# Hybrid decoder layer on eight cores: score sums by TensorE, row maxima ahead of a weight split, and three steps moved near the end

## The chip, the cores and the metric

The kernel runs on the 8 cores of one Trainium2 chip, two dies of four cores. Each core computes one block of 128 tokens of the output. The metric is device microseconds of the slowest core. Three runs of the kernel before took 388.01, 402.11 and 386.9 us; the median is 388.01 us.

## The reference

One decoder layer, with 1024 tokens, width 1024 and one batch. After an RMS norm that is modulated by a conditioning vector, one wide projection feeds two branches:

```
aq, ak, av, az, mq, mk, mv, mo, mz, mi, mf, ga, gm = split(h @ w_in)
att = sliding_window_attention(rope(aq), rope(ak), av, sinks)      # window 128
y_att = (att * silu(az)) @ w_att_branch
hm = mlstm_chunkwise(silu(conv(mq)), silu(conv(mk)) / 16, mv, mi, logsigmoid(mf))
hm = rmsnorm_per_head(hm) * m_norm_w * sigmoid(mo)
y_m = (hm * silu(mz)) @ w_m_branch
x = rmsnorm(x + gate * ((sigmoid(ga) * y_att + sigmoid(gm) * y_m) @ w_out))
```

The matrix memory (mLSTM) divides each token's numerator by max(|sum of its decayed scores|, exp(-m)). That sum over all keys, here called nq, is one of the things that the change computes in another way. m is a running maximum over the gate rows.

## The kernel before

Every core has the whole sequence up to its own block, in 8 blocks of 128 tokens, the own block last. Weights come as chunks of 1024 x 512 in four quarters of 512 KB each; SyncE's queue loads them in the order of the list CHUNKS (k0, mq0, mq1, k1, adag, kv, aq0, aq1, az0, az1, mo0, ...) into a ring of 8 slots, and each load waits until the unit that had the slot before has been used. Float32 precision is kept by splitting: ScalarE copies a raw quarter into its high half (`split_high`, line 395), VectorE subtracts that from the raw (`split_low`, line 401), and TensorE makes three passes, high by high, low by high and high by low (`passes`, lines 482 to 484). So each quarter goes through DMA, ScalarE, VectorE and TensorE, and each engine works through its instructions strictly in the order in which they are written out; that hand-written order is what the change edits.

The stages in order, with the names that the prediction uses:

- *k0 and the gate rows.* The norm, the modulation, half of the mLSTM keys, and the gate columns. The query projection is done in four tiles (`query_tiles`, line 558: mq00, mq01, mq10, mq11); `query_in` on ScalarE takes a tile out of its PSUM banks and frees them, `convolve_query` on VectorE filters it.
- *k1.* VectorE brings the row maxima (row_t, m_row, m_top, m_first) to one number per head; TensorE multiplies m_first by a one (row_m, line 734) and then starts key tile 4 (key4) in the banks 2 and 3 that the third query tile (mq10) had. After the first half of key4 come g_col (line 740) and m_bc, which need row_em from VectorE, and the second half.
- *Scores.* `key_query` (line 592) makes the scores of a head against all keys, `decay_scores` weighs them (at_f), `sum_scores` sums them over the eight blocks with a reduction on VectorE (line 1497), and the split makes at_hi and at_lo. Beside this GpSimd forms the residual gate (`gate_sums`, lines 1237 to 1243) out of the chunk adag; a quarter of kv is loaded into the slot of a quarter of adag when that quarter's gate sum is done.
- *kv, aq, az.* kvo and kvp are the projection kv of the own block and the block before. When kvp is done, SyncE starts loading x a second time (x2), interleaved with az0, az1 and mo0. kt, qt are transposes of the rotated keys and queries. TensorE sums nq over partitions with a matmul by ones (line 774), ScalarE copies it (nq_bc, line 1074), TensorE transposes that (nqc, line 785), VectorE turns it into the denominator h_rec. `scores` (line 604) are the attention scores, `weighted_x` (u0 to u7) the decayed scores times x. Chunk mo0 follows u0, then pt0 (transposed probabilities, line 615) and mo1.
- *The end.* mv0 and mv1 make the mLSTM output of two heads each. `square_head` sums squares, `head_out` scales, TensorE transposes the result (hmt0, hmt1, line 661), `hm_high` and `hm_low` split it, and the branch product wm0, wm1 is taken in halves (`branch_part`), with gm1 in two parts between. The gate is broadcast over the partitions by a float32 matmul by ones (line 846), `merge` joins the branches, mt0 and mt1 are transposes, wo0 and wo1 the output product.

Of the kernel before, what the change touches and what calls it, by code (L numbers as in the profile page):

```python
# [7 lines left out]
F32 = mybir.dt.float32  # L8
# [7 lines left out]
P = 128  # L16
# [9 lines left out]
MH = 4  # L26
# [139 lines left out]
def build(nc, x, weights, ada, vec_pack, row_pack, selectors, w_gates, positions, sinks, inv_freq, b_gate, final_w, out):  # L166
    with ExitStack() as ctx:
        def sem(name):
            return ctx.enter_context(nc.semaphore(name))
# [4 lines left out]
        def place(name, shape, dt, offset):  # L174
            return nc.alloc_sbuf_tensor_at(name, shape, dt, offset=base + offset)
# [98 lines left out]
        nq_sum = place("nq_sum", [P, MH, P], F32, mo_mz_at)  # L274
# [55 lines left out]
        def bank(b):  # L330
            return pp[:, b, :]

        def wide(name):
# [33 lines left out]
        x2_hi_made, x2_ready, nq_summed, nq_copied, u_shifted, u_made, u_hi_made, u_ready = (  # L367
            sem(n) for n in ("x2_hi_made", "x2_ready", "nq_summed", "nq_copied", "u_shifted", "u_made", "u_hi_made", "u_ready"))
# [16 lines left out]
        def emptied(eng, name):  # L385

            for b in BANKS[name]:
                if BANK_USE[name, b]:
                    eng.wait_ge(bank_free[b], BANK_USE[name, b])
# [88 lines left out]
        def _(pe):  # L478
# [7 lines left out]
            def filled(ins, name, n=0):  # L486
                ins.then_inc(bank_full[BANKS[name][n]], 1)
# [90 lines left out]
            def own_chunk(name, chunk=None):  # L578
                token_chunk(name, chunk or name, lambda k: ho_hi[:, k, :], lambda k: ho_lo[:, k, :])
# [48 lines left out]

            def weighted_x(d):

                name = f"u{d}"
                emptied(pe, name)
                for n in range(NB):
                    if d == 0:
                        pe.wait_ge(at_ready, 2 * MH)
                        pe.wait_ge(x2_ready, n + 1)
                    ins = passes(bank(BANKS[name][0]), (x2_hi[:, d, n, :], x2_lo[:, d, n, :]), (at_hi[:, n, :], at_lo[:, n, :]),
                                 n == 0, n == NB - 1)
                filled(ins, name)
# [132 lines left out]
            emptied(pe, "nq")  # L772
            pe.wait_ge(nq_summed, MH)
            filled(pe.matmul(bank(BANKS["nq"][0]), ones[:, :], nq_sum[:, :, :].rearrange("p h c -> p (h c)"), start=True, stop=True), "nq")
# [6 lines left out]
            own_chunk("az0")  # L781
            emptied(pe, "nqc")
# [4 lines left out]
            pe.wait_ge(qk_turned, 3)  # L787
            scores(0)
            own_chunk("az1")
            weighted_x(0)  # L790
# [46 lines left out]
            turn_tiles("hmt0", h_out, 0)  # L837
            gm1_part(0)
# [4 lines left out]
            emptied(pe, "gate")  # L843
            pe.wait_ge(gate_stepped, UNITS * GATE_STEPS)
            for half in range(2):
                filled(pe.matmul(bank(BANKS["gate"][half]), ones[:, :], gate_acc[:, half * HALF:(half + 1) * HALF], start=True, stop=True), "gate", half)
# [15 lines left out]
        def _(act):  # L862
# [117 lines left out]
            split_high(act, "k1")  # L980
            key_out(2)
            query_in(2)
            query_in(3)
# [3 lines left out]
            act.activation(ho_lo[:, :, :], ht_lo[:, :, OWN * P:].bitcast(F32), ACT.Copy).then_inc(ho_made, 1)  # L987
            act.wait_ge(q_conv, 3 * KT)
# [84 lines left out]
            full(act, "nq")  # L1073
            act.activation(nq_bc[:, :, :].rearrange("p h c -> p (h c)"), bank(BANKS["nq"][0]), ACT.Copy).then_inc(nq_copied, 1)
            release("nq", nq_copied, 1)
# [7 lines left out]
            for n in range(3, NB):  # L1083
                x_high(n)
            for n in range(2):
                token_out(f"az{n}", half_of(att, n), ACT.Silu, az_made)
                release(f"az{n}", az_made, n + 1)
# [79 lines left out]
            split_high(act, "wm0", (0, 1))  # L1167
            square_head(2)
            square_head(3)
            hm_high(0)  # L1170
# [109 lines left out]
        def _(dve):  # L1280
# [144 lines left out]
            for part in range(2):  # L1425
# [32 lines left out]
            split_low(dve, "k1")  # L1458

# [7 lines left out]
                                     op0=ALU.mult, op1=ALU.max).then_inc(row_dve, 1)  # L1467
            convolve_query(0)
# [25 lines left out]
            def sum_scores(h):  # L1494

                dve.wait_ge(at_made, 2 * h + 2)
                dve.tensor_reduce(nq_sum[:, h, :], at_f[:, :, h * P:(h + 1) * P].rearrange("p n c -> p c n"), AX.X, ALU.add).then_inc(nq_summed, 1)

            def score_low(h, half):
                dve.wait_ge(at_hi_made, 2 * h + half + 1)  # L1500
                dve.wait_ge(nq_summed, h + 1)
                n = slice(4 * half, 4 * half + 4)
                t = slice(h * P, (h + 1) * P)
                dve.tensor_tensor(at_lo[:, n, t], at_f[:, n, t], at_hi[:, n, t].bitcast(F32), ALU.subtract).then_inc(at_ready, 1)
# [24 lines left out]
            sum_scores(0)  # L1529
# [5 lines left out]
            sum_scores(1)  # L1535
# [6 lines left out]
            sum_scores(2)  # L1542
# [40 lines left out]
            sum_scores(3)  # L1583
# [75 lines left out]

            full(dve, "nqc")  # L1660
# [9 lines left out]

            for n in range(3, NB):
                x_low(n)
            softmax(0)
            split_low(dve, "mo0")
# [106 lines left out]
            split_low(dve, "wm0", (0, 1))  # L1781
            hm_low(0)
            head_out(1)
# [123 lines left out]
```

## Time and profile before

The profile is of one execution that took 391.08 us; its slowest core, core 7, spans 389.3 us, so 1.8 us lie around the span. That execution is 3.07 us above the median of the three runs.

| | |
|---|---|
| three runs | 386.9, 388.01, 402.11 us |
| profiled execution, span of core 7 | 391.08 us, 389.3 us |
| spans of cores 0 to 7 | 386.1, 380.8, 387.2, 385.6, 384.0, 379.7, 381.2, 389.3 us |
| busy on core 7 | PE 349.0 us (90%), VectorE 285.3 (73%), ScalarE 249.6 (64%), GpSimd 56.0 (14%) |
| chain that ended last | PE 60%, DMA 11%, issue 11%, VectorE 7%, SyncE's queue 7%, ScalarE 2% |

A row of the timeline gives the start in us from the span's start, the duration, the engine, the line, the operation with its tiles and sizes, and in square brackets how long the engine had been idle before it and what ended that. PEclk is the clock granted to TensorE as a share of full speed: 1.00 is the level of 2.4 GHz, 0.50 that of 1.2 GHz. Matmuls overlap in the records: their pace is the distance of their starts.

### The profile page before, as it was taken

How to read it: one execution, taken by the hardware profiler on the slowest of the kernel's cores; microseconds unless marked ns; L12 is line 12 of the kernel's file. 1: busy time of each engine (PE TensorE's matmuls, PEld its weight loads, DVE VectorE, ACT ScalarE, POOL GpSimd, SP SyncE). 2: the span in 40 equal slices, each digit the busy share in tenths (PEclk: the TensorE clock that was granted, in tenths of full speed). 3: DMA queues.
4: the chain of work that ended last, by engine and by line, in shares of the span. 5: the costliest groups of instructions: out<-in, count | busy, mean ns of one | idle time of the engine just before them, and what ended most of it. 6: DMA issues, size and time to landing. Idle time of an engine off the chain costs nothing.

```text
span 389.3 us, 5049 instructions; the slowest of 8 cores (379.7 to 389.3 us)
## 1 busy us (share of the span) xinstructions
PE 349.0 (90%) x1848; PEld 287.2 (74%) x1848; DVE 285.3 (73%) x424; ACT 249.6 (64%) x365; POOL 56.0 (14%) x64
## 2 busy tenths in 40 slices
PE   0879799999959999999888969999999999969993
PEld 0667577779948888878666748888888888957682
DVE  0665977846389988699997987457497777675875
ACT  3865565246375556987557997687797756763742
POOL 3410000300002799910000000000000000110000
PEclk9999999999969999999999969999999999997998
DMA  7999943007794101175999978154549885697801
GB/s 187 324 336 335 343 138 108 2 0 217 215 262 173 48 8 54 56 247 166 272 295 293 300 264 262 55 170 162 178 145 303 293 267 218 183 320 214 310 2 54
DMA packets 28146, 75.70 MB, mean 194 GB/s; under 512 B 2901, under 2 KB 11093, under 8 KB 26586
## 3 DMA queue, kind: packets, MB, share of 16 engines
q1 hardware_dynamic: 27834, 74.85, 60.0%
q10 hardware_dynamic: 288, 0.52, 0.4%
q8 instruction: 15, 0.25, 0.2%
q14 instruction: 9, 0.07, 0.1%
HBM read 74.84 MB, written 0.52 MB: 194 GB/s over the span
## 4 chain that ended last, share of the span: by engine, by line
PE 60%; DMA 11%; issue 11%; DVE 7%; SPq 7%; ACT 2%; POOL 0%; POOLq 0%; ACTq 0%; DVEq 0%
PE pp L482 17%; PE pp L483 16%; PE pp L484 16%; DMA raw<-weights 11%; SPq L432 4%; PE pp L592 3%; PE pp L558 2%; DVE acc L1301 2%; PE pp L625 2%; SPq L423 2%; DVE x_lo L1597 2%; DVE w_lo L401 1%; SPq L436 1%; PE pp L701 1%; DVE ht_lo L1338 1%
## 5 line engine op out<-in xcount | busy, mean ns | idle before, releaser
L401 DVE TENSOR_TENSOR w_lo<-raw,w_hi 128x1024 fp32r<-128x1024 f32 x84 | 98.7, 1221 | 18.1 <-ACT w_hi L395 17.3
L395 ACT ACTIVATE w_hi<-raw 128x1024 fp32r<-128x1024 f32 x84 | 84.8, 1053 | 23.7 <-DMA raw<-weights 22.6
L482 PE MATMUL pp<-ht_hi,w_hi 128*128 128x512 f32 x128 | 52.5, 410 | 1.8 <-ACTq L928 1.2
L483 PE MATMUL pp<-ht_lo,w_hi 128*128 128x512 f32 x128 | 50.9, 398 | 0.0
L484 PE MATMUL pp<-ht_hi,w_lo 128*128 128x512 f32 x128 | 50.7, 396 | 0.0
L482 PE MATMUL pp<-w_hi,ho_hi 128*128 128x512 f32 x104 | 43.7, 420 | 6.5 <-DVE w_lo L401 6.3
L484 PE MATMUL pp<-w_hi,ho_lo 128*128 128x512 f32 x104 | 42.0, 404 | 0.0
L483 PE MATMUL pp<-w_lo,ho_hi 128*128 128x512 f32 x104 | 42.0, 404 | 0.0
L1393 DVE SCALAR_TENSOR_TENSOR keys<-pp,vec,keys 128x1021 f32<-128x1021 f32 (+2 forms) x24 | 30.8, 1282 | 0.9
L482 PEld LDWEIGHTS pp<-ht_hi,w_hi 128*128 128x128 f32 x128 | 24.7, 193 | 8.3 <-issue 1.9
L482 PEld LDWEIGHTS pp<-w_hi,ho_hi 128*128 128x128 f32 x104 | 20.2, 194 | 13.8 <-issue 8.0
L484 PEld LDWEIGHTS pp<-ht_hi,w_lo 128*128 128x128 f32 x128 | 24.6, 192 | 5.4
L483 PEld LDWEIGHTS pp<-ht_lo,w_hi 128*128 128x128 f32 x128 | 24.6, 192 | 4.6
L482 PE MATMUL pp<-at_hi,x_hi 128*128 128x512 f32 x64 | 25.3, 395 | 0.2 <-DVE x_lo L1597 0.2
L483 PE MATMUL pp<-at_lo,x_hi 128*128 128x512 f32 x64 | 24.9, 390 | 0.0
L484 PE MATMUL pp<-at_hi,x_lo 128*128 128x512 f32 x64 | 24.9, 390 | 0.0
L484 PEld LDWEIGHTS pp<-w_hi,ho_lo 128*128 128x128 f32 x104 | 20.1, 193 | 5.0
L483 PEld LDWEIGHTS pp<-w_lo,ho_hi 128*128 128x128 f32 x104 | 20.3, 195 | 4.2
L895 ACT ACTIVATE xt<-xt,shift,scale 128x512 f32<-128x512 f32 x16 | 13.0, 812 | 16.2 <-DVE scale L1322 16.1
L499 PE MATMUL pp<-vec,x_in 128*128 128x128 f32 x64 | 10.5, 319 | 13.0 <-DVE x_in L1309 12.9
L499 PEld LDWEIGHTS pp<-vec,x_in 128*128 128x128 f32 x64 | 8.5, 165 | 14.8 <-issue 13.9
L1241 POOL TENSOR_TENSOR ada_tile<-ada_tile 128x1024 f32<-128x1024 f32 (+2 forms) x12 | 18.4, 1536 | 0.9
(255 smaller groups left out, 707.8 us busy)
## 6 DMA issues: line engine op xcount, KB each, us to landing
raw<-weights SPq DMA_DIRECT2D x92, 512.0 KB, 6.1
ada_tile<-ada SPq DMA_DIRECT2D x12, 1024.0 KB, 13.1
x_in<-x SPq DMA_DIRECT2D x8, 512.0 KB, 10.6
x<-x SPq DMA_DIRECT2D x8, 512.0 KB, 10.9
aside_raw<-weights SPq DMA_DIRECT2D x8, 512.0 KB, 6.7
fin_w<-final_w SPq DMA_DIRECT2D x1, 512.0 KB, 9.2
res<-x SPq DMA_DIRECT2D x1, 512.0 KB, 10.6
vec<-vec_pack ACTq DMA_DIRECT2D x1, 256.0 KB, 4.2
```

What stands on the lines that cost most here:

```text
L395: act.activation(w_hi[s][:, :, :], raw[s][:, :, :], ACT.Copy).then_inc(hi_made, 1)
L401: dve.tensor_tensor(w_lo[s][:, :, :], raw[s][:, :, :], w_hi[s][:, :, :].bitcast(F32), ALU.subtract).then_inc(lo_made, 1)
L423: sp.dma_start(raw[s][:, :, :], weights[UNIT_ROW[name] + q]).then_inc(slot_loaded[s], 16)
L432: sp.dma_start(x2[:, :, n, :], x_v[:, n, :].rearrange("p (d c) -> p d c", c=P)).then_inc(x_loaded[n], 16)
L482: pe.matmul(o, lh, rh, start=first, stop=False)
L483: pe.matmul(o, lh, rl, start=False, stop=False)
L484: return pe.matmul(o, ll, rh, start=False, stop=last)
L499: ins = pe.transpose(bank(BANKS[f"xt{n}"][half])[:, j * P:(j + 1) * P], x_in[:, n, (4 * half + j) * P:(4 * half + j + 1) * P], ident)
L592: ins = pe.matmul(bank(BANKS[name][n // 4])[:, (n % 4) * P:(n % 4 + 1) * P], keys[:, h % 2, f, n * P:(n + 1) * P], query[:, 2 * h + f, :], ...
L895: act.activation(h, h, ACT.Identity, scale=scale[:, k:k + 1], bias=shift[:, k:k + 1]).then_inc(h_made, 1)
L1241: pool.tensor_tensor(tile[:, 0:n, :], tile[:, 0:n, :], tile[:, n:2 * n, :], ALU.add).then_inc(gate_stepped, 1)
L1393: dve.scalar_tensor_tensor(out=k[:, late:], in0=wide(f"key{c}")[:, 0:S - late], scalar=col(V_CK, 4 * c + j), in1=k[:, late:], op0=ALU.mult ...
```

## The change

Six edits, each of which moves instructions; only the first changes how something is computed.

1. nq is summed over the blocks by TensorE: the four VectorE reductions (`sum_scores`) and the float32 matmul go, and `score_totals` multiplies at_hi and at_lo of each block by a tile of ones (ones_r, copied once by ScalarE), 16 matmuls of 512 columns into one bank. It stands between the attention scores of the first pair and az1.
2. The transposes nqc move from behind az0 to behind u0, ScalarE's copy nq_bc from ahead of q_t to behind the last x_high, and VectorE's denominator from behind az1's split to behind mo0's.
3. VectorE takes the row maxima after the first low half of k1 instead of after all four.
4. ScalarE takes the third query tile between k1's second and third high halves, and the fourth ahead of key_out(2).
5. TensorE broadcasts the gate ahead of gm1's first part instead of behind wm1's first half.
6. ScalarE makes hm_t's first high half after one quarter of wm0 and ahead of the squares of heads 2 and 3; VectorE makes its low half ahead of wm0's second quarter.

The core of the diff:

```diff
+            def score_totals():
+
+                emptied(pe, "nq")
+                pe.wait_ge(ones_copied, 1)
+                pe.wait_ge(at_ready, 2 * MH)
+                for n in range(NB):
+                    pe.matmul(bank(BANKS["nq"][0]), ones_r[:, :], at_hi[:, n, :], start=(n == 0), stop=False)
+                    ins = pe.matmul(bank(BANKS["nq"][0]), ones_r[:, :], at_lo[:, n, :], start=False, stop=(n == NB - 1))
+                filled(ins, "nq")
...
-            emptied(pe, "nq")
-            pe.wait_ge(nq_summed, MH)
-            filled(pe.matmul(bank(BANKS["nq"][0]), ones[:, :], nq_sum[:, :, :].rearrange("p h c -> p (h c)"), start=True, stop=True), "nq")
...
             own_chunk("az0")
+            pe.wait_ge(qk_turned, 3)
+            scores(0)
+            score_totals()
+            own_chunk("az1")
+            weighted_x(0)
             emptied(pe, "nqc")
             pe.wait_ge(nq_copied, 1)
             for h in range(MH):
                 ins = pe.transpose(bank(BANKS["nqc"][0])[:, h * P:(h + 1) * P], nq_bc[:, h, :], ident)
             filled(ins, "nqc")
-            pe.wait_ge(qk_turned, 3)
-            scores(0)
-            own_chunk("az1")
-            weighted_x(0)
...
             turn_tiles("hmt0", h_out, 0)
+            emptied(pe, "gate")
+            pe.wait_ge(gate_stepped, UNITS * GATE_STEPS)
+            for half in range(2):
+                filled(pe.matmul(bank(BANKS["gate"][half]), ones[:, :], gate_acc[:, half * HALF:(half + 1) * HALF], start=True, stop=True), "gate", half)
             gm1_part(0)
...
-            split_high(act, "k1")
+            split_high(act, "k1", (0, 1))
+            query_in(2)
+            split_high(act, "k1", (2, 3))
+            query_in(3)
             key_out(2)
-            query_in(2)
-            query_in(3)
...
-            split_high(act, "wm0", (0, 1))
+            split_high(act, "wm0", (0,))
+            hm_high(0)
             square_head(2)
             square_head(3)
-            hm_high(0)
+            split_high(act, "wm0", (1,))
...
-            split_low(dve, "k1")
-
+            split_low(dve, "k1", (0,))
             full(dve, "row_t")
...
+            split_low(dve, "k1", (1, 2, 3))
             convolve_query(0)
...
-            def sum_scores(h):
-
-                dve.wait_ge(at_made, 2 * h + 2)
-                dve.tensor_reduce(nq_sum[:, h, :], at_f[:, :, h * P:(h + 1) * P].rearrange("p n c -> p c n"), AX.X, ALU.add).then_inc(nq_summed, 1)
...
-            split_low(dve, "wm0", (0, 1))
+            split_low(dve, "wm0", (0,))
             hm_low(0)
+            split_low(dve, "wm0", (1,))
```

VectorE at the start of k1, before (w_lo4 to w_lo7 are the low halves of k1's four quarters; m_row, m_top and m_first lead to TensorE's row_m):

```order
L1457 TENSOR_REDUCE row_x_97<-row_g_91 32x1
L401 TENSOR_TENSOR w_lo4_123<-raw4_115,w_hi4_131 128x1024
L401 TENSOR_TENSOR w_lo5_124<-raw5_116,w_hi5_132 128x1024
L401 TENSOR_TENSOR w_lo6_125<-raw6_117,w_hi6_133 128x1024
L401 TENSOR_TENSOR w_lo7_126<-raw7_118,w_hi7_134 128x1024
L1461 COPY m_row_99<-pp 1x64
L1464 TENSOR_REDUCE m_top_100<-m_row_99 1x4
L1466 SCALAR_TENSOR_TENSOR m_first_101<-m_row_99,m_top_100 1x4
```

and with the change:

```order
L1468 TENSOR_REDUCE row_x_97<-row_g_91 32x1
L401 TENSOR_TENSOR w_lo4_123<-raw4_115,w_hi4_131 128x1024
L1471 COPY m_row_99<-pp 1x64
L1474 TENSOR_REDUCE m_top_100<-m_row_99 1x4
L1476 SCALAR_TENSOR_TENSOR m_first_101<-m_row_99,m_top_100 1x4
L401 TENSOR_TENSOR w_lo5_124<-raw5_116,w_hi5_132 128x1024
L401 TENSOR_TENSOR w_lo6_125<-raw6_117,w_hi6_133 128x1024
L401 TENSOR_TENSOR w_lo7_126<-raw7_118,w_hi7_134 128x1024
```

The three small instructions have passed three low halves.

TensorE from the end of az0 to the start of az1, before (w_hi7 is az0's last quarter, w_hi0 az1's first):

```order
L482 MATMUL pp<-w_hi7_134,ho_hi_169 128x512
L483 MATMUL pp<-w_lo7_126,ho_hi_169 128x512
L484 MATMUL pp<-w_hi7_134,ho_lo_170 128x512
L785 MATMUL pp<-vec_182,nq_bc_188 128x128 x4
L604 MATMUL pp<-k_t_156,q_t_155 128x256 x8
L482 MATMUL pp<-w_hi0_127,ho_hi_169 128x512
```

and with the change (the pair of lines 635 and 636 comes eight times):

```order
L484 MATMUL pp<-w_hi7_134,ho_lo_170 128x512
L604 MATMUL pp<-k_t_156,q_t_155 128x256 x8
L635 MATMUL pp<-at_hi_81,ones_r_181 128x512
L636 MATMUL pp<-at_lo_82,ones_r_181 128x512
...
L482 MATMUL pp<-w_hi0_127,ho_hi_169 128x512
```

The transposes have left this place and 16 matmuls have come ahead of az1.

ScalarE in the end stage, before (w_hi0 to w_hi3 are gm1's first two quarters and wm0's first two, w_hi4 and w_hi5 wm1's first two):

```order
L395 ACTIVATE w_hi2_129<-raw2_113 128x1024
L395 ACTIVATE w_hi3_130<-raw3_114 128x1024
L1150 ACTIVATE h_out_106,h_ssq_219<-pp,h_rec_218 128x256 x2
L1157 ACTIVATE hm_t_hi_163<-pp,vec_182 128x128 x4
L395 ACTIVATE w_hi4_131<-raw4_115 128x1024
L395 ACTIVATE w_hi5_132<-raw5_116 128x1024
```

and with the change:

```order
L395 ACTIVATE w_hi2_129<-raw2_113 128x1024
L1167 ACTIVATE hm_t_hi_163<-pp,vec_182 128x128 x4
L1160 ACTIVATE h_out_106,h_ssq_219<-pp,h_rec_218 128x256 x2
L395 ACTIVATE w_hi3_130<-raw3_114 128x1024
L395 ACTIVATE w_hi4_131<-raw4_115 128x1024
L395 ACTIVATE w_hi5_132<-raw5_116 128x1024
```

hm_t's high half has passed the split of wm0's second quarter and the two squares.

## Rows read from the trace of the kernel before

**Rows 1.** View of the cores: span and mean granted clock.

```profile
core 0: 386.1 us, clock 0.974
core 7: 389.3 us, clock 0.971
```

**Rows 2.** Timeline of TensorE, core 7, around k1's start and kv's.

```profile
110.80 0.18 PE L734 MATMUL pp<-ones,m_first 1*4 1x1 f32 x2 [3.26 <-DVE m_first L1466]
112.14 0.77 PE L482 MATMUL pp<-ht_hi,w_hi 128*128 128x512 f32 x1 [1.16 <-ACTq L928]
120.15 0.25 PE L740 MATMUL pp<-vec,row_g 32*128 32x32 f32 x1
...
170.69 0.47 PE L482 MATMUL pp<-w_hi,ho_hi 128*128 128x512 f32 x1
```

**Rows 3.** Busy time by stretch, core 7; PEclk third from last.

```profile
112.20:117.00 4.80, 4.80 (x12) 3.74 (x13) 4.34 (x19) 2.85 (x5) 0.00 (x0) 0.50 0.95 259
131.00:141.00 10.00, 10.00 (x46) 8.26 (x45) 9.35 (x13) 3.47 (x4) 7.08 (x6) 1.00 0.16 55
350.30:355.40 5.10, 5.10 (x12) 3.92 (x13) 3.40 (x5) 0.58 (x1) 0.00 (x0) 0.50 0.74 222
```

**Rows 4.** Timeline of VectorE, core 7, around k1's start.

```profile
109.93 0.20 DVE L1461 COPY m_row<-pp 1x64 f32<-1x64 f32 x1
...
116.03 0.28 DVE L1478 SCALAR_TENSOR_TENSOR row_em<-row_b,row_m 4x128 f32<-4x128 f32 x1
```

**Rows 5.** Timeline of ScalarE, core 7, k1's second high half.

```profile
104.94 1.06 ACT L395 ACTIVATE w_hi<-raw 128x1024 fp32r<-128x1024 f32 x1 [3.07 <-DMA raw<-weights]
```

**Rows 6.** Timelines of GpSimd, VectorE and ScalarE, core 7, scores and kv.

```profile
140.60 5.33 POOL L1241 TENSOR_TENSOR ada_tile<-ada_tile 128x1024 f32<-128x1024 f32 x3
160.68 4.53 POOL L1241 TENSOR_TENSOR ada_tile<-ada_tile 128x1024 f32<-128x1024 f32 x3
...
142.96 2.37 DVE L1504 TENSOR_TENSOR at_lo<-at_f,at_hi 128x512 fp32r<-128x512 f32 x2 [0.32 <-DVE keys L1393]
168.11 1.29 DVE L1504 TENSOR_TENSOR at_lo<-at_f,at_hi 128x512 fp32r<-128x512 f32 x2
...
169.90 1.06 ACT L395 ACTIVATE w_hi<-raw 128x1024 fp32r<-128x1024 f32 x1 [0.18 <-DMA raw<-weights]
```

**Rows 7.** Timeline of TensorE, core 7: aq1's, mo0's and mo1's first matmul.

```profile
192.96 0.47 PE L482 MATMUL pp<-w_hi,ho_hi 128*128 128x512 f32 x1 [1.79 <-DVE w_lo L401]
...
227.56 0.76 PE L482 MATMUL pp<-w_hi,ho_hi 128*128 128x512 f32 x1 [3.19 <-DVE w_lo L401]
...
236.59 0.48 PE L482 MATMUL pp<-w_hi,ho_hi 128*128 128x512 f32 x1
```

**Rows 8.** Groups by line, core 7 (busy us, mean ns | idle): the score reductions.

```profile
L1497 DVE TENSOR_REDUCE nq_sum<-at_f 128x128 f32<-128x1024 f32 x4 | 8.2, 2040 | 0.6
```

**Rows 9.** Timelines of VectorE and ScalarE, core 7: mo1's lows; nq's copy, az1's last quarter.

```profile
233.85 2.36 DVE L401 TENSOR_TENSOR w_lo<-raw,w_hi 128x1024 fp32r<-128x1024 f32 x2 [0.26 <-ACT w_hi L395]
...
206.93 0.57 ACT L1074 ACTIVATE nq_bc<-pp 128x512 f32<-128x512 f32 x1
...
214.37 1.06 ACT L395 ACTIVATE w_hi<-raw 128x1024 fp32r<-128x1024 f32 x1 [0.29 <-DMA raw<-weights]
```

**Rows 10.** Timelines of ScalarE and TensorE, core 7, the end stage.

```profile
344.74 1.06 ACT L395 ACTIVATE w_hi<-raw 128x1024 fp32r<-128x1024 f32 x1 [2.60 <-DMA raw<-weights]
...
347.85 1.15 ACT L1157 ACTIVATE hm_t_hi<-pp,vec 128x128 fp32r<-128x128 f32 x4
...
343.56 0.60 PE L661 MATMUL pp<-vec,h_out 128*128 128x128 f32 x4
350.20 0.79 PE L482 MATMUL pp<-w_hi,hm_t_hi 128*128 128x512 f32 x1 [3.24 <-DVE hm_t_lo L1757]
...
359.01 1.88 PE L846 MATMUL pp<-gate_acc,ones 128*128 128x512 f32 x4
...
367.18 0.60 PE L661 MATMUL pp<-vec,merged 128*128 128x128 f32 x4
```

More of the change, by code:

```diff
@@ L273, in build @@
         mo_mz = place("mo_mz", [P, D], F32, mo_mz_at)
-        nq_sum = place("nq_sum", [P, MH, P], F32, mo_mz_at)
+        ones_r = place("ones_r", [P, P], F32R, mo_mz_at)
         vec = own("vec", [P, V_N])
@@ L366, in build @@
         mo_made, mz_made, mz_used = sem("mo_made"), sem("mz_made"), sem("mz_used")
-        x2_hi_made, x2_ready, nq_summed, nq_copied, u_shifted, u_made, u_hi_made, u_ready = (
-            sem(n) for n in ("x2_hi_made", "x2_ready", "nq_summed", "nq_copied", "u_shifted", "u_made", "u_hi_made", "u_ready"))
+        x2_hi_made, x2_ready, ones_copied, nq_copied, u_shifted, u_made, u_hi_made, u_ready = (
+            sem(n) for n in ("x2_hi_made", "x2_ready", "ones_copied", "nq_copied", "u_shifted", "u_made", "u_hi_made", "u_ready"))
         gate_stepped, gate_ready, ga_made, gm_made, att_hi_made, att_ready, y_att_made = (
@@ L842, in _ @@
             branch_part(1, 0)
[L843 to L846, printed above, removed]
             branch_part(0, 1)
@@ L987, in _ @@
             act.activation(ho_lo[:, :, :], ht_lo[:, :, OWN * P:].bitcast(F32), ACT.Copy).then_inc(ho_made, 1)
+            act.activation(ones_r[:, :], ones[:, :], ACT.Copy).then_inc(ones_copied, 1)
             act.wait_ge(q_conv, 3 * KT)
@@ L1072, in _ @@
                 x_high(n)
-            full(act, "nq")
-            act.activation(nq_bc[:, :, :].rearrange("p h c -> p (h c)"), bank(BANKS["nq"][0]), ACT.Copy).then_inc(nq_copied, 1)
-            release("nq", nq_copied, 1)
             for n in range(2):
@@ L1084, in _ @@
                 x_high(n)
+            full(act, "nq")
+            act.activation(nq_bc[:, :, :].rearrange("p h c -> p (h c)"), bank(BANKS["nq"][0]), ACT.Copy).then_inc(nq_copied, 1)
+            release("nq", nq_copied, 1)
             for n in range(2):
@@ L1492, in decay_scores @@
                 dve.nop().then_inc(bank_free[b], 1)
-            def sum_scores(h):
-                dve.wait_ge(at_made, 2 * h + 2)
-                dve.tensor_reduce(nq_sum[:, h, :], at_f[:, :, h * P:(h + 1) * P].rearrange("p n c -> p c n"), AX.X, ALU.add).then_inc(nq_summed, 1)
             def score_low(h, half):
                 dve.wait_ge(at_hi_made, 2 * h + half + 1)
-                dve.wait_ge(nq_summed, h + 1)
                 n = slice(4 * half, 4 * half + 4)
@@ L1528, in _ @@
             decay_scores(0, 1)
-            sum_scores(0)
             convolve_key(4)
@@ L1534, in _ @@
             decay_scores(1, 1)
-            sum_scores(1)
             convolve_key(5)
@@ L1541, in _ @@
                 decay_scores(2, half)
-            sum_scores(2)
             for half in range(2):
@@ L1582, in _ @@
                 decay_scores(3, half)
-            sum_scores(3)
             for half in range(2):
@@ L1658, in _ @@
             split_low(dve, "az1")
+            for n in range(3, NB):
+                x_low(n)
+            softmax(0)
+            split_low(dve, "mo0")
             full(dve, "nqc")
@@ L1669, in _ @@
             dve.reciprocal(h_rec[:, :], h_den[:, :]).then_inc(den_step, 1)
[L1671 to L1674, printed above, removed]
             denominators(0)
```

## The prediction, made before the changed kernel was run

> **What bounds the kernel now.** I read the view of the cores first: core 7 is the slowest, 3.2 us behind core 0 [rows 1]. Then TensorE's timeline, for every place where it stands still after the keys have begun. On core 7 there are three large ones. At k1's start it waits 3.26 us for m_first and then 1.16 us for a bank that ScalarE frees [rows 2]. At mo0 it waits 3.19 us for a low half [rows 7]. At wm0 it waits 3.24 us for hm_t's low half [rows 10]. Third, the busy time by stretch: behind the first and the last of these the granted clock is 0.50, and 12 matmuls of 512 columns take 5.1 us, or 0.425 each, where 46 matmuls, nearly all of that size, take 10.0 us, or 0.22 each, at 1.00 [rows 3]. So a fall of the clock costs 0.2 us a matmul, 2.4 us for twelve. Everything else that the change touches counts only as far as it shortens these stretches, or as what TensorE gains reaches the next one.
>
> **Part A, k1 (edits 3 and 4).** TensorE is done with the query tiles at 110.80 - 3.26 = 107.54 [rows 2]. The instruction at the head of the way to m_first, m_row, starts at 109.93, behind four low halves [rows 4]; m_first is out 0.8 us later. With the change it waits for one low half, over before 104, and the wait is gone. The bank wait goes too: ScalarE copies the third tile after its second high half, which ends at 104.94 + 1.06 = 106.0 [rows 5], so about 107; the other two high halves end at about 108.1 and 109.1, and with 1.18 us a low half, half of 2.36 for two [rows 9] the last low half is there at 110.6. key4's first half then runs from 107.8 to 113.3, 24 matmuls at 0.23, and needs its last quarter at 111.9: no stall.
>
> What is late next is row_em. VectorE's work on the tiles still begins at 110.6, as the three halves moved behind the maxima take what they took, and row_em starts at 116.03 as before [rows 4]. So g_col comes at about 116.4 instead of 120.15 [rows 2], a lead of 3.75 us, after 3 us of idleness. If the clock falls there for twelve matmuls the lead is 1.35.
>
> This lead then meets kv's fourth quarter. Its slot is free only when GpSimd's fourth gate sum is done, and its high half waited for its DMA and began at 169.90 [rows 6]; the low half is ready at 169.90 + 1.06 + 1.3 = 172.3. GpSimd starts these sums when ScalarE has made m_bc, which the change doesn't bring forward. TensorE began kvo at 170.69 [rows 2] and came to its fourth quarter 18 matmuls later, at 174.9. So at most 174.9 - 172.3 = 2.6 us get through. Between 1.35 and 2.6 I take 2.2, which is a fall of eight matmuls.
>
> GpSimd may be later still. Three adds of a gate sum took 5.33 us beside a pair of at_lo, and the pair 2.37; 4.53 and 1.29 where they didn't meet [rows 6]. With TensorE ahead and the reductions gone, head 2's at_lo and kv's first low halves fall into the fourth gate sum: 0.8 us, and 1.8 of 2.6 are left, which the range has. The Trainium skill (SBUF — State Buffer, section "SBUF: two separate sides") says that a VectorE instruction with two SBUF inputs and a GpSimd instruction that reads SBUF exclude each other for the whole instruction; the trace agrees, with 5.33 against 4.53. By that rule one whole low half, 1.2 us, could also be added, and the time would be up to 0.8 above mine.
>
> **Part B, kvp to mo1 (edits 1 and 2).** The loads of x2, az0 and az1 start behind kvp, and az1's last quarter came to a ScalarE that had waited for it [rows 9], so this stage moves with part A's lead and not more. Removed: four reductions of 2.04 us [rows 8]. The first three stand beside TensorE work and cost nothing; the fourth lies ahead of aq1, where TensorE waited 1.79 us [rows 7], but az1's landing comes later and takes that back. Added: 16 matmuls at 0.22 [rows 3], 3.5 us, into the time in which TensorE waits for az1; TensorE then leaves u0 about when VectorE, bound by az1 and x_low, has mo0's first low half. If that cover were gone they would cost 3.5 us less the float32 sum that leaves. ScalarE's copy of ones is one small instruction ahead of a wait for VectorE's last tile. The four nqc transposes fill part of mo0's gap, so that gap shrinks from 3.19 to about 1 us and the clock should not fall.
>
> But mo0 isn't the end of this stage. Behind it pt0 and mo1 wait for ScalarE: the splits of mo0, the exponentials, u0's high half and mo1's split. nq_bc, 0.57 us [rows 9], now lies on this way, behind az1's landing. Before, mo1's first low half was ready at 233.85 + 1.18 = 235.03 [rows 9] and TensorE came at 236.59 [rows 7]. With the change it is ready 0.57 later, and TensorE is waiting: gain 236.59 - 235.03 - 0.57 = **1.0 us**, ends 0 (TensorE's clock falls again) and 3.2 (the whole gap).
>
> **Part C, the end (edits 5 and 6).** wm0's first high half ends at 344.74 + 1.06 = 345.8; hm_t's high half takes 1.15 and ended at 349.0 [rows 10]. Moved ahead, it ends at 346.95, and the low half, taken as long, at 348.2. ScalarE's three other items (two squares, wm0's second high half) end where hm_t did, at 349.0, so wm0's second low half is there at 350.3. TensorE fills the time: hmt0 at 343.56, the gate (at most 1.88), gm1's first part (2.8), until 348.6. Then wm0's two quarters end at about 351.7, at full clock. Before, they began at 350.20 and ended near 355.4 [rows 3, 10]. From there VectorE sets the pace: head_out 1.2, wm1's two low halves 2.4, hm_low 1.2, wm0's and wm1's last four 4.9, which is 360.0; TensorE ends the branch 1.4 us and some issue later, about 362.1, and mt0 follows, where it was at 367.18 [rows 10]: 5.1 us, 0.2 of which is lost at mt1, as VectorE's merges come a little later there. **4.9 us** on core 7. The gate slots are not in the way: wm1's last quarters are asked for up to 1.9 us later behind gm1, but ScalarE splits them only after hm_t's second half and the gate's copy. On a core whose clock doesn't fall at wm0 2.4 of this isn't there to gain: 2.5.
>
> **The sum.** Core 7: 2.2 + 1.0 + 4.9 = 8.1 us, a span of 381.2, and 391.08 - 8.1 = 383.0 for such an execution. The median, 388.01, lies 3.07 below the profiled execution, about as core 0 lies below core 7 [rows 1]; I take it that the runs behind the median mostly lacked the third fall. For them the gain is 5.7, or 382.3; with the fall 8.1, or 379.9. I take 6.5 between them: **381.5 us**.
>
> **The rivals.**
> - *The clock falls again ahead of mo1.* pt0 comes 1 to 2 us before mo1 can start, with only eight transposes there. For it: seconds of idleness and short matmuls behind mo0. Against: after 1.79 us idle the first matmul of aq1 took 0.47, while after 3.19 to 4.4 it took 0.76 to 0.79 [rows 2, 7, 10]. Price 2.4: about 384. Chance 0.17.
> - *The lead is not capped.* GpSimd's sums end sooner as the reductions leave VectorE, and kv is there: part A gives 3.75 and the falls are gone on all cores: 388.01 - 3.75 - 1.0 - 4.9 = 378.4. Against: the sums before kv met at_lo pairs, not the reductions. Chance 0.12.
> - *The maxima bring nothing.* If k1's later quarters land late, key4 waits for low halves instead, and part A is 0: 388.01 - 3.5 = 384.5 or so. ScalarE did wait 3.07 us for the second quarter [rows 5]. Chance 0.07.
> - *Slower: the clock.* The change leaves TensorE idle for short times in more places: g_col, aq1, the transposes of q, the attention scores, mo1. If such stretches are enough to bring 0.50, each costs 2.4; from the fourth on, the 8.1 is lost, and with five it is 388.01 + 12 - 8.1 = 391.9. Against it stands the 0.47 after 1.79 us. Chance 0.06.
>
> **How the numbers follow.** My forecast, 379.9 to 383.5, has 0.58. A measurement of this kernel tells about 2% from no change, that is 380.25 and 395.8. Faster by more: a quarter of the forecast's chance, the uncapped case and little else, 0.30. Slower by more: a part of the last rival only, 0.04. The rest, 0.66, is within 2%. The range reaches from the uncapped case, 378, to the first and third rival together, 386.5.
>
> **What will show it.** Right: row_m without a wait behind the query tiles, g_col near 116.4, mo0 with under 1.5 us of idleness and full clock behind it, mo1 waiting 1 to 2 us for its low half, wm0's start near 348 less the lead of about 3. Wrong: kv's fourth quarter arriving with GpSimd's sums elsewhere than 166; a clock of 0.50 ahead of mo1; VectorE idle between head_out and merge, which would mean that another engine or a load sets the end.

## The result, and the profile after

The changed kernel takes 385.94 us in the median of 20 runs, the kernel before 388.54 in 20 runs beside it: a ratio of 0.9936, 95% interval 0.9915 to 0.9956. It is 2.6 us faster where 6.5 were forecast. Executions in which the cores of a die showed a lower granted clock and took some per cent longer are left out of every ratio and every mean span. The profiled execution took 387.59 us and spans 385.8 on its slowest core, which is now core 3. Core 7, from which the forecast was worked out, is among the fast ones. View of the cores, answering to [rows 1]:

```profile
core 3: 385.8 us, clock 0.984
...
core 6: 384.3 us, clock 0.985
core 7: 379.0 us, clock 0.992
```

On core 7 nearly all came as predicted. TensorE's timeline at k1, answering to [rows 2]: row_m without a wait, then g_col, which waits for row_em; the two starts behind it lie 0.44 us apart, the pace of the clock of 0.50 in [rows 3].

```profile
107.02 0.19 PE L744 MATMUL pp<-ones,m_first 1*4 1x1 f32 x2
...
115.69 0.21 PE L750 MATMUL pp<-vec,row_g 32*128 32x32 f32 x1 [2.82 <-DVE row_em L1489]
...
116.87 0.64 PE L482 MATMUL pp<-ht_hi,w_hi 128*128 128x512 f32 x1
117.31 0.63 PE L483 MATMUL pp<-ht_lo,w_hi 128*128 128x512 f32 x1
```

Timeline of TensorE on core 7, mo1 and the end, answering to [rows 7, 10]: mo1 waits 1.79 us, wm0 waits for nothing, and mt0 is there 10 us sooner than before.

```profile
232.51 0.47 PE L482 MATMUL pp<-w_hi,ho_hi 128*128 128x512 f32 x1 [1.79 <-DVE w_lo L401]
...
339.47 0.60 PE L671 MATMUL pp<-vec,h_out 128*128 128x128 f32 x4
344.43 0.39 PE L482 MATMUL pp<-w_hi,hm_t_hi 128*128 128x512 f32 x1
...
357.18 0.60 PE L671 MATMUL pp<-vec,merged 128*128 128x128 f32 x4
```

Core 3 lost elsewhere. Of the 6.8 us by which it ends behind core 7, 3.4 were there when the query tiles ended, at 110.53 against 107.09. Then its GpSimd ended the fourth gate sum late, kv's fourth quarter (loaded into the slot that this sum frees) came late to ScalarE, and TensorE stood still in kvo for 3.60 us and then ran 13 matmuls in 5.5 us at a clock of 0.51. Timelines of GpSimd, ScalarE and TensorE and the busy time by stretch, core 3, answering to [rows 3, 6]:

```profile
162.03 5.25 POOL L1252 TENSOR_TENSOR ada_tile<-ada_tile 128x1024 f32<-128x1024 f32 x3
167.37 1.59 POOL L1254 TENSOR_TENSOR gate_acc<-gate_acc,ada_tile 128x256 f32<-128x256 f32 x1
...
174.40 1.06 ACT L395 ACTIVATE w_hi<-raw 128x1024 fp32r<-128x1024 f32 x1 [6.80 <-DMA raw<-weights]
...
176.76 0.80 PE L482 MATMUL pp<-w_hi,ho_hi 128*128 128x512 f32 x1 [3.60 <-DVE w_lo L401]
```

```profile
176.80:182.30 5.50, 5.50 (x13) 4.35 (x14) 5.04 (x9) 4.09 (x5) 0.00 (x0) 0.51 0.52 210
```

So the question for the runs: is the gain lost because another core, with another wait, becomes the slowest, or was each part worth less than forecast on most cores?

To answer it, the starts of the same matmuls were taken from the traces of all eight cores. Means over the eight, in us (g_col, s0, kvo, kvp, sc0, u0, mo1, hmt0 are the first matmuls of these steps; "queries" is the end of the query tiles):

| profile | queries to g_col | g_col to s0 | kvo to kvp | kvp to sc0 | sc0 to u0 | u0 to mo1 | hmt0 to TensorE's end |
|---|---|---|---|---|---|---|---|
| before | 11.87 | 6.79 | 5.67 | 32.67 | 9.36 | 17.62 | 35.49 |
| after | 8.25 | 8.56 | 6.62 | 31.36 | 11.51 | 16.14 | 33.00 |
| A alone | 8.17 | 8.34 | 5.87 | 33.54 | 8.94 | 17.06 | 34.56 |
| B alone | 10.76 | 6.79 | 5.61 | 31.50 | 11.71 | 16.11 | 35.26 |
| C alone | 11.13 | 6.79 | 5.67 | 33.05 | 9.09 | 17.25 | 33.00 |

### The profile page after: what moved, and what is told of

The parts are those of the page before. It is cut to its first block, busy times and chain, and to the rows that moved or that the text cites. A ratio compares the mean times of both kernels' runs of the same rounds, so it can differ in the third digit from the quotient of the medians.

```text
span 385.8 us, 5066 instructions; the slowest of 8 cores (376.4 to 385.8 us)
## 1 busy us (share of the span) xinstructions
PE 348.8 (90%) x1862; PEld 289.5 (75%) x1862; DVE 283.8 (74%) x420; ACT 248.6 (64%) x366; POOL 58.3 (15%) x64
## 4 chain that ended last, share of the span: by engine, by line
PE 50%; DVE 11%; issue 10%; DMA 9%; POOL 8%; ACT 7%; SPq 4%; POOLq 0%; DVEq 0%; ACTq 0%
PE pp L482 13%; PE pp L483 13%; PE pp L484 13%; DMA raw<-weights 5%; POOL ada_tile L1252 4%; DMA x_in<-x 3%; POOL ada_tile L1248 3%; SPq L432 3%; ACT w_hi L395 2%; DVE w_lo L401 2%; DVE query L1422 2%; PE pp L625 2%; PE pp L499 1%; PE pp L558 1%; ACT x_hi L1045 1%
## 5 line engine op out<-in xcount | busy, mean ns | idle before, releaser
L401 DVE TENSOR_TENSOR w_lo<-raw,w_hi 128x1024 fp32r<-128x1024 f32 x84 | 100.3, 1237 | 18.3 <-ACT w_hi L395 17.1
L482 PEld LDWEIGHTS pp<-w_hi,ho_hi 128*128 128x128 f32 x104 | 19.8, 190 | 13.2 <-DVE w_lo L401 4.8
L499 PE MATMUL pp<-vec,x_in 128*128 128x128 f32 x64 | 11.6, 359 | 14.9 <-DVE x_in L1320 14.9
L484 PEld LDWEIGHTS pp<-w_hi,ho_lo 128*128 128x128 f32 x104 | 19.8, 191 | 4.8
L483 PEld LDWEIGHTS pp<-w_lo,ho_hi 128*128 128x128 f32 x104 | 19.8, 191 | 4.4 <-issue 0.2
L499 PEld LDWEIGHTS pp<-vec,x_in 128*128 128x128 f32 x64 | 10.6, 191 | 15.7 <-issue 11.5
L1252 POOL TENSOR_TENSOR ada_tile<-ada_tile 128x1024 f32<-128x1024 f32 (+2 forms) x12 | 19.8, 1647 | 0.9
```

The lines of the kernel that those rows point to most:

```text
L401: dve.tensor_tensor(w_lo[s][:, :, :], raw[s][:, :, :], w_hi[s][:, :, :].bitcast(F32), ALU.subtract).then_inc(lo_made, 1)
L482: pe.matmul(o, lh, rh, start=first, stop=False)
L483: pe.matmul(o, lh, rl, start=False, stop=False)
L484: return pe.matmul(o, ll, rh, start=False, stop=last)
L499: ins = pe.transpose(bank(BANKS[f"xt{n}"][half])[:, j * P:(j + 1) * P], x_in[:, n, (4 * half + j) * P:(4 * half + j + 1) * P], ident)
L1252: pool.tensor_tensor(tile[:, 0:n, :], tile[:, 0:n, :], tile[:, n:2 * n, :], ALU.add).then_inc(gate_stepped, 1)
```

## The experiments

**The parts alone.** Part A is k1's block on ScalarE and VectorE, on the kernel before:

```diff
-            split_high(act, "k1")
-            key_out(2)
+            split_high(act, "k1", (0, 1))
             query_in(2)
+            split_high(act, "k1", (2, 3))
             query_in(3)
+            key_out(2)
...
-            split_low(dve, "k1")
+            split_low(dve, "k1", (0,))
...
+            split_low(dve, "k1", (1, 2, 3))
             convolve_query(0)
```

> The kernel before with edits 3 and 4 alone. Theory 1 (GpSimd's gate sums cap the lead): g_col comes 3 to 4 us sooner on every core, but a core whose kv quarter is late gives 2 to 4 us of it back in front of kvo, and the slowest of eight cores is such a core; the median gains 0.5 to 2 us. Rival (the clock eats it): the wait for row_em still brings half clock for some 8 matmuls, so that kvo starts under 2 us sooner on all cores alike, gain 0 to 1 us with no wait at kvo. Rival (part A as forecast): 2.2 us on all cores.

388.68 us, ratio 0.9978 (0.9948 to 1.0008), an interval that holds no change as well. The mean span of the eight cores fell from 383.9 to 382.7 us: 1.2, give or take 0.6. From the table: g_col comes 3.1 us sooner (8.2 against 11.25, the mean of the three profiles without A), and 1.6 of it go at once, since behind the new wait for row_em the next matmuls start 0.43 us apart: 8.3 to 8.4 us from g_col to s0 on four of the eight cores and 9.85 on two, in place of 6.79, which stood on all 24 cores without A. kvo to kvp took 0.2 to 0.9 us more than 5.67 on three cores. Theory 1 and the clock rival both hold a share, and the clock's is the larger one.

Part B is the score sums by TensorE with all that moves for them:

```diff
-            filled(pe.matmul(bank(BANKS["nq"][0]), ones[:, :], nq_sum[:, :, :].rearrange("p h c -> p (h c)"), start=True, stop=True), "nq")
...
             scores(0)
+            score_totals()
             own_chunk("az1")
             weighted_x(0)
...
+            full(act, "nq")
+            act.activation(nq_bc[:, :, :].rearrange("p h c -> p (h c)"), bank(BANKS["nq"][0]), ACT.Copy).then_inc(nq_copied, 1)
```

> The kernel before with edits 1 and 2 alone. As forecast: 1.0 us. Theory 1 (the stage between kvp and u0 is set by the loads): u0 stays, and from u0 to mo1 1.5 us go (17.6 us to 16.1 us in the mean of eight cores of the two profiles), so the median gains 1 to 1.5 us. Rival (score_totals delay u0): u0 comes later by 1 to 3 us and the median is not better than before.

389.18 us, ratio 0.9993 (0.9966 to 1.0019), mean span 383.9 as before: nothing. sc0 came 1.2 us sooner behind kvp and mo1 1.5 us sooner behind u0, but u0 came 2.3 us later behind sc0. Six of eight cores show 11.3 us there, which is TensorE's work without a wait: the 16 matmuls are covered for 1.2 us of 3.5 only. Both the theory and its rival are half right, and the two halves nearly cancel: from kvp to mo1 it is 59.3 us against 59.65 before.

Part C is the gate ahead of gm1 and hm_t's high half ahead of wm0's second quarter, edits 5 and 6 as shown above.

> The kernel before with edits 5 and 6 alone. From hmt0 to TensorE's end 33.0 us on every core, as in the profile of the change. A core of the kernel before took 34.2 us without the fall of the clock at wm0 and up to 39.2 with it, so the gain is 1.2 us to 6.1 us by core. Theory 1 (the slowest core of an execution mostly has no such fall): the median gains 1.2 to 2 us. Rival (as forecast): 2.5 to 4.9 us.

387.36 us, ratio 0.9955 (0.9928 to 0.9982); mean span 381.9, so 2.0 us. From hmt0 to the end 33.0 us on all eight cores, within 0.02. In the kernel before it was 34.2 to 34.4 on four of its cores, 35.3 to 37.1 on three and 39.15 on core 7. The cause stands in ScalarE's and TensorE's rows of core 5 of the kernel before, against those of core 7 in [rows 10]:

```profile
340.62 1.14 ACT L1157 ACTIVATE hm_t_hi<-pp,vec 128x128 fp32r<-128x128 f32 x4
...
343.36 0.50 PE L482 MATMUL pp<-w_hi,hm_t_hi 128*128 128x512 f32 x1 [0.99 <-DVE hm_t_lo L1757]
```

Here wm0's quarters did not come late, hm_t's high half came 1.7 us behind hmt0 instead of 4.3, and TensorE waited 0.99 us and not 3.24. On core 7 a load that was 2.6 us late stood ahead of hm_t's high half. The change takes hm_t out from behind that load: it is worth 6 us where the load is latest, and 1.2 where it is not late. On the three cores between, hm_t's high half began 3.2 to 3.5 us behind hmt0. The two edits were not run apart, so what the sooner gate adds is not shown.

The three alone sum to 3.2 us of mean span, and to 0.74% of the median; together they gave 0.64%. Within the intervals there is no sign that they disturb each other. Nor did the choice of the slowest of eight eat the gain: the slowest core's span fell by 0.9 us with A and 2.1 with C, where the mean fell by 1.2 and 2.0. The gain was too small in each part.

**What stands in the way of A's lead.** GpSimd's first two sums each one place sooner, in the changed kernel:

```diff
+            gate_sums(0)
             mask_own(0)
-            gate_sums(0)
+            gate_sums(1)
             mask_own(1)
-            gate_sums(1)
             gate_sums(2)
```

> The changed kernel, with GpSimd's first gate sum ahead of the own-block mask of head 0, and its second ahead of that of head 1; nothing else is moved. GpSimd stands idle for 50 us before the first mask, so the sums should end 6 to 10 us sooner (165 to 169 us in the changed kernel) and kv's fourth slot come free as much sooner. Theory 1 (the cap): no core waits for kv's fourth quarter at kvo, kvp starts 59 to 60 us plus 5.7 us behind the query tiles on all cores, and the median gains 1 to 3 us on the changed kernel, 4 to 5.5 us on the one before. Rival (the loads between kvp and u0 set the time): kvp comes sooner but u0 does not, and the median stays within 0.7 us of the changed kernel's 385.9. Rival (contention): the sums now stand beside the convolution of the queries, which takes longer, and g_col or s0 comes 1 us later or more.

393.32 us, ratio 1.0112 (1.0074 to 1.0150): slower by 1.1%. The wait at kvo is gone, 5.60 us to kvp on all eight cores, as theory 1 has it; but the contention rival decides, with 14.7 us from the queries to g_col in place of 8.25. Timelines of GpSimd and VectorE on core 7, the convolution of the queries beside the first sum:

```profile
109.95 3.62 POOL L1248 TENSOR_TENSOR ada_tile<-ada_tile,silu_c 128x2048 f32<-128x2048 f32 x1 [38.07 <-DMA ada_tile<-ada]
113.64 4.48 POOL L1252 TENSOR_TENSOR ada_tile<-ada_tile 128x1024 f32<-128x1024 f32 x3
...
109.92 3.80 DVE L1414 TENSOR_SCALAR xq<-xq,vec 128x3 f32<-128x3 f32 x2
113.75 5.97 DVE L1422 SCALAR_TENSOR_TENSOR query<-xq,vec,query 128x128 f32<-128x128 f32 x6
```

Two VectorE instructions that take 0.35 us and six that take 1.91 stood until GpSimd's were over, and GpSimd lost nothing: its 3.62 and 4.48 us are what they were.

**The loads behind kvp.** Half of each second load of x, in the changed kernel; the other half is left out, and the half that is there is used twice:

```diff
-                sp.dma_start(x2[:, :, n, :], x_v[:, n, :].rearrange("p (d c) -> p d c", c=P)).then_inc(x_loaded[n], 16)
+                sp.dma_start(x2[:, 0:KT // 2, n, :], x_v[:, n, 0:D // 2].rearrange("p (d c) -> p d c", c=P)).then_inc(x_loaded[n], 16)
```

> The changed kernel, with each of the eight second loads of x cut to half of its columns (0.25 MB instead of 0.5 MB), and the halves that are there used twice; that part of the output is left out. 2 MB less lie on the queue ahead of az1's last quarter. Theory 1 (the loads of one core, which share a path with its neighbour's, set az1's landing, and with it the slowest core): az1's last high half comes 2 us sooner or more, mo1 follows by 20.4 us as now, the cores that lose 3 to 5 us between kvp and u0 are gone, and the median is 2 to 5 us below the changed kernel's 385.9 (381 to 384). Rival (TensorE, with the score sums in front of az1, already sets u0 on all but a few cores): u0 stays within 0.5 us on most cores, and the median is 385 to 386.

379.94 us, ratio 0.980 (0.9777 to 0.9824): theory 1. From kvp to mo1 54.75 us in place of 59.0, with 56.2 on the worst core in place of 62.4. az1's last high half began 31.2 to 34.1 us behind kvp instead of 36.2 to 41.0. u0 came only 0.9 us sooner, as the rival has it, since TensorE is the bound there; but in the changed kernel mo1 isn't bound by u0. With half of x it is: mo1 follows u0 by 12.7 to 13.0 us on every core, with a wait of 0.2 to 0.4. Rows of the changed kernel on its cores 7, 6 and 3, az1's last quarter on ScalarE and mo1 on TensorE, answering to [rows 9]:

```profile
210.78 1.06 ACT L395 ACTIVATE w_hi<-raw 128x1024 fp32r<-128x1024 f32 x1 [0.29 <-DMA raw<-weights]
...
216.31 1.06 ACT L395 ACTIVATE w_hi<-raw 128x1024 fp32r<-128x1024 f32 x1 [0.30 <-DMA raw<-weights]
237.68 0.47 PE L482 MATMUL pp<-w_hi,ho_hi 128*128 128x512 f32 x1 [1.79 <-DVE w_lo L401]
...
217.84 1.06 ACT L395 ACTIVATE w_hi<-raw 128x1024 fp32r<-128x1024 f32 x1 [0.37 <-DMA raw<-weights]
239.22 0.47 PE L482 MATMUL pp<-w_hi,ho_hi 128*128 128x512 f32 x1 [1.79 <-DVE w_lo L401]
```

From the end of that high half to mo1 it is 20.31 us on core 6, 20.32 on core 3 and 20.67 on core 7; 20.32, within 0.03, on six of eight cores here, and on all eight in the profile of B alone. It is ScalarE's chain: the last x_high, nq_bc, az's Silu, mo0's splits, the exponentials, u0's and mo1's high halves. What comes ahead of it is the loads: that high half ended 37.2 to 42.1 us behind kvp, by core, in this one execution.

**The cost of the sums.** Two of the 16 matmuls of `score_totals`; the sum over the other seven blocks is left out:

```diff
-                for n in range(NB):
-                    pe.matmul(bank(BANKS["nq"][0]), ones_r[:, :], at_hi[:, n, :], start=(n == 0), stop=False)
...
+                pe.matmul(bank(BANKS["nq"][0]), ones_r[:, :], at_hi[:, OWN, :], start=True, stop=False)
```

> The changed kernel, with the score sums over the own block alone: 2 of the 16 matmuls, the rest of that sum is left out. Theory 1 (14 matmuls at 0.22 us stand uncovered on TensorE, but ScalarE's chain behind az1's landing sets mo1): from sc0 to u0 9 to 9.5 us instead of the 11.3 us that stand on seven of eight cores of the changed kernel, mo1 no more than 0.7 us sooner, the median within 1 us of 385.9. Rival (the uncovered matmuls are what part B lost): u0 and mo1 come 2 us sooner, and the median is 383.5 to 384.5.

385.41 us, ratio 0.9947 (0.9918 to 0.9975), not to be told from the changed kernel's 0.9936. From sc0 to u0 it took 10.15 us where 9 to 9.5 were expected, so u0 came 1.7 us sooner behind kvp, but mo1 only 0.3. mo1 still stood 20.3 us behind az1's last high half on all eight cores. So the uncovered sums cost nothing in the end, and part B is worth nothing because ScalarE's chain sets mo1.

**The clock at g_col.** The row maxima's last steps ahead of the convolution of the queries, and ScalarE's copies of g_col and m_bc ahead of its Silu:

```diff
             split_low(dve, "k1", (1, 2, 3))
-            convolve_query(0)
-            convolve_query(1)
             full(dve, "row_m")
...
+            convolve_query(0)
+            convolve_query(1)
             convolve_query(2)
...
-            act.wait_ge(q_conv, 3 * KT)
-            act.activation(query[:, :, :], query[:, :, :], ACT.Silu).then_inc(q_ready, 1)
             full(act, "g_col")
...
+            act.wait_ge(q_conv, 3 * KT)
+            act.activation(query[:, :, :], query[:, :, :], ACT.Silu).then_inc(q_ready, 1)
             key_out(3)
```

> The changed kernel, with the row of running maxima (m_col, row_m, row_em) ahead of all four tiles of VectorE's convolution of the queries, and ScalarE's copies of g_col, e_col and m_bc ahead of its Silu of the query. Theory 1: row_em is out at about 111.5 us, before key4's first half ends at 112.7, so TensorE's wait of 1.7 to 3.2 us there and the half clock behind it (1.6 us) are gone; s0 waits for the query's Silu instead and comes about 2 us sooner; GpSimd's sums start 2 to 3 us sooner, so the lead passes kv; the median is 383 to 385. Rival (kv's fourth quarter caps it all the same, or the loads behind kvp): s0 comes 2 us sooner, kvp or u0 does not, and the median is 385.3 to 386.3. Rival (a new wait): s0 comes no sooner than now, because the query's last tile is no sooner.

382.66 us, ratio 0.9860 (0.9839 to 0.9882): better than both kernels, and theory 1, with a little more than it forecast. g_col comes 5.71 us behind the queries on all eight cores, without a wait; kvp comes 4.1 us sooner behind them than in the changed kernel, and kvo to kvp is 5.83 (6.34 at most, 10.97 in the changed kernel). The loads take 1.2 of that back, with 60.2 us from kvp to mo1. Timelines of VectorE and TensorE on core 4, its slowest:

```profile
112.52 0.28 DVE L1487 SCALAR_TENSOR_TENSOR row_em<-row_b,row_m 4x128 f32<-4x128 f32 x1
...
114.45 0.25 PE L750 MATMUL pp<-vec,row_g 32*128 32x32 f32 x1
...
123.02 3.81 PE L592 MATMUL pp<-query,keys 128*128 128x128 f32 x32 [1.61 <-ACT query L1009]
```

**GpSimd's idle time.** On top of that, the second gate sum ahead of head 1's mask:

```diff
-            mask_own(1)
             gate_sums(1)
+            mask_own(1)
```

> The kernel of the run before this one, and GpSimd's second gate sum ahead of the own-block mask of head 1, into the 2.68 us for which GpSimd stands idle there. Its sums then end 2.7 us sooner than in that run. Theory 1 (the cap): from kvo to kvp 5.6 us on all eight cores, and the median 0.3 to 1.5 us below that run's. Rival (kv no longer binds once the maxima are first): the same as that run within 0.3 us. Rival (the mask of head 1 then comes too late for ScalarE's decay, which reads it some 20 us behind GpSimd's start): TensorE waits at key6 or s2, and the run is slower than that one by 1 us or more.

387.01 us, ratio 0.9962 (0.9936 to 0.9988), 4.4 us slower than the run before it, and not for a reason that was written down: the mask is in time (on core 2 it ends at 141.86, and ScalarE reads it at 150.08). The sum now runs beside VectorE's work on the rotation angles, and on all eight cores TensorE waits 2.8 to 2.9 us ahead of kvo for a low half, for which it waited 0.5 at most with the maxima first. Timelines of VectorE, GpSimd and TensorE on core 2, then VectorE's row of the kernel with the maxima first:

```profile
130.85 8.18 DVE L1526 SCALAR_TENSOR_TENSOR ang<-turns,ang 128x64 f32<-128x64 f32 x4
...
130.73 3.60 POOL L1248 TENSOR_TENSOR ada_tile<-ada_tile,silu_c 128x2048 f32<-128x2048 f32 x1
134.40 4.55 POOL L1252 TENSOR_TENSOR ada_tile<-ada_tile 128x1024 f32<-128x1024 f32 x3
...
169.97 0.77 PE L482 MATMUL pp<-w_hi,ho_hi 128*128 128x512 f32 x1 [2.89 <-DVE w_lo L401]
```

```profile
129.08 1.00 DVE L1526 SCALAR_TENSOR_TENSOR ang<-turns,ang 128x64 f32<-128x64 f32 x4
```

Four instructions of 0.25 us stood for 8.18. In the time in which GpSimd had stood idle, VectorE had done this work unhindered.

**ScalarE's chain, shortened; and part B taken out.** Both on the kernel with the maxima first. The first moves three tiles of x ahead of az1's splits:

```diff
+            for n in range(3, 6):
+                x_high(n)
             split_high(act, "az1")
-            for n in range(3, NB):
-                x_high(n)
+            x_high(6)
             full(act, "nq")
...
+            token_out("az0", half_of(att, 0), ACT.Silu, az_made)
+            x_high(7)
+            token_out("az1", half_of(att, 1), ACT.Silu, az_made)
```

The second is the kernel with the maxima first and without edits 1 and 2. In a first series the two took 402.97 and 402.58 us in the median beside 400.02 of the kernel before, with a granted clock of 0.85 to 0.92 on most cores; nothing follows from it, and a second series was run.

> The kernel of the run on x's tiles again, whose first series had hardly an undisturbed execution. Theory 1 (ScalarE's chain behind az1's last high half sets mo1): mo1 17 to 19 us behind it in place of 20.3, 1 to 2.5 us sooner behind kvp, median 380 to 381.7. Rival (x's last tile or TensorE sets mo1): mo1 within 0.5 us behind kvp, median 382 to 383.5.

382.20 us, ratio 0.9796 (0.9750 to 0.9841). mo1 stands 58.2 us behind kvp instead of 60.2, and the mean span of the cores is 375.9 instead of 377.3. On the six cores where az1's last quarter can be told from mo0's splits, mo1 comes 17.8 to 19.6 us behind its high half. So theory 1 holds for where mo1 stands; the median, 0.5 us below that of the maxima first, settles no gain, and the two intervals just meet. The two series differ by more than that: the kernel before took 390.92 us beside this run and 388.6 beside the other.

> The kernel with the maxima first and without part B again, whose first series had hardly an undisturbed execution. Theory 1: mo1 19.7 to 21.2 us behind az1's last high half, from kvp to mo1 within 0.5 us of the kernel with B, median within 0.8 us of 382.7. Rival (B is worth what was forecast): 1 us slower or more. Rival (the uncovered sums cost): 1 us faster or more.

382.41 us, ratio 0.9790 (0.9747 to 0.9833). mo1 is 19.8 to 21.4 us behind az1's last high half; from kvp to mo1 59.6 against 60.2, mean span 377.2 against 377.3. No gain of part B shows here either. Whether it costs something stays open: by the medians the two kernels are equal within 0.3 us, by the ratios, 0.9790 against 0.9860, the one without B is faster, but they come from two series with different times of the kernel before.

## Why the prediction was right, and where it failed

- **The mechanisms** held on the core they were read from. row_m waits for nothing, g_col came at 115.69 where 116.4 was said, wm0 starts where it was expected, mo1 waits 1.79 us for its low half where 1 to 2 were said. TensorE's end on core 7 came from 382.71 to 372.46 us, more than the 8.1 that the sum gave. That it was more is in part luck: the stages of A, B and C gained 1.4, 2.3 and 6.2 us there, for 2.2, 1.0 and 4.9, and 1.7 of the 2.3 are loads that were quicker in this execution (az1's last high half began 36.3 us behind kvp, 38.0 before).
- **The sum** failed, in all three terms and mostly for one reason. Part A was priced 2.2 us and measured 1.2 (mean span), B 1.0 and 0.0, C 4.9 or 2.5 and 2.0: 3.2 in place of 6.5. All three were taken from core 7, which was the slowest because its waits were among the longest of the eight at each place. From the queries to g_col it had 12.6 us, where the three profiles without A average 11.25. From az1's last high half to mo1 it had 21.16, and two others about as much, where five of the eight cores had 19.8 to 20.2; after, it is 20.67 on core 7 and 20.32 on most others, a gain of 0.5 and a loss of 0.2 to 0.5. From hmt0 to the end it had 39.15, where four cores had 34.2 to 34.4. In the next execution another core has another long wait.
- **The step that failed** is the one from core 7 to the rest: "I take it that the runs behind the median mostly lacked the third fall. For them the gain is 5.7". It took core 7's rows and left out the clock at wm0 alone, 2.5 for part C. The late load was part of what made core 7 slow, and without it 1.2 is left; parts A and B were carried over whole, 2.2 and 1.0, where the cores gave 1.2 and 0.0. The other seven cores stood in the same trace.
- **Part A's range**, 1.35 to 2.6, held the fall of the clock at g_col (eight matmuls on core 7) and kv's fourth quarter. Both came: the first on seven of the eight cores of the changed kernel, the second on three, with 1.3, 1.4 and 5.4 us over the 5.6 from kvo to kvp. The 1.2 that was measured lies just below that range.
- **Part B's cover** was told wrongly. TensorE's wait for az1 covered 1.2 us of the 3.5. That part B gives nothing has the other cause, which the prediction did name: nq_bc's 0.57 us lies on ScalarE's chain. 19.75 us, the shortest chain without B, and 0.57 are the 20.32 that stand on nearly every core with it. The forecast's 1.0 us is the gain of a core where TensorE came to mo1 late; in the kernel before three of the eight were such cores.
- **The rivals.** The clock didn't fall ahead of mo1 in the changed kernel's profile. But that rival is not out: after the same 1.79 us of waiting the first 7 or 8 matmuls of mo1 started 0.43 us apart on one core with B alone and on three with the maxima first, and these four had 108.5 to 109.3 us from mo1 to hmt0, where the changed kernel had 106.9 to 107.1. The lead was capped, and the maxima brought something. The slower rival's place was right in one point, the clock falls at g_col on nearly all cores; its price wasn't. The median lies outside the forecast's 379.9 to 383.5, but inside the range of 378 to 386.5, and within 2% of no change.
- **The contention** of GpSimd and VectorE, kept as 0.8 us in the range, showed in the sums: 5.24 and 5.25 us for the adds of the third and fourth sum on core 3, 4.60 and 4.51 before.

## What to carry to other kernels

Price a wait on all cores, not on the slowest: the slowest core is slow because of waits that the others don't have, and a change that removes them makes another core the slowest. A wait that is ended sooner is gone only if the work behind the next one moves too: here the row maxima had to go ahead of the whole convolution, and that was worth more than the change itself. Before an idle engine is given work sooner, look at what the engines that share memory with it do in that time.

## What the runs showed of the hardware

In two stretches VectorE stood still for whole GpSimd instructions, and GpSimd kept its time. 1.91 us of scalar_tensor_tensor became 5.97 and 1.00 became 8.18, the length of GpSimd's 3.60 and 4.55 beside it together, and also two tensor_scalar of 128 x 3, 0.35 us, became 3.80 beside GpSimd's 3.62. The Trainium skill (SBUF — State Buffer, section "SBUF: two separate sides") says that a VectorE instruction with two SBUF inputs, or in a mode that uses two ports, and a GpSimd instruction exclude each other for the whole instruction, and that the one that starts first goes on. The traces agree with the exclusion; in both of these stretches it is VectorE that loses, while in the kernel before, beside at_lo, GpSimd too took longer, 5.33 us for 4.53 [rows 6].

After 1.7 to 3.2 us without a matmul, at g_col, the next 5 to 10 matmuls of 512 columns started 0.43 us apart, the pace of the clock of 0.50, on seven of the eight cores of the changed kernel; from g_col to s0 that cost 1.5 to 3.2 us. The eighth had stood for 1.74 us and lost nothing, and core 1, one of the seven, for 1.71: the length of the wait alone does not decide it here.

The loads behind kvp may be shared between neighbours. In the 30 us from 6 us behind kvp on, over eleven profiles, a core moved 264 to 317 GB/s at a DMA share of 0.92 to 1.04. Cores 0 and 1, 2 and 3, 4 and 5, 6 and 7 together moved 573 in the mean. The rates of such neighbours run against each other (correlation -0.32 in 44 pairs, -0.17 without the profile of part C alone); of three other ways to pair the cores none shows that (-0.03 to 0.11). The Trainium skill (HBM Reference, section "Specifications (TRN2)") says that two cores share a memory's bandwidth. The runs point to it weakly and don't prove it: no run stilled one core of a pair.
